# VectorE's order in a recurrence channel, a written table of filler places, and the FFN convolution in five groups

### What is the reference?

```python
def rglru_direction(xc, wa, ba, wx, bx, lam, h0, reverse):
    r = jax.nn.sigmoid(block_diag(xc, wa, ba).astype(F32))
    i = jax.nn.sigmoid(block_diag(xc, wx, bx).astype(F32))
    log_a = -RG_C * r * jax.nn.softplus(-lam.astype(F32))
    a = jnp.exp(log_a)
    u = jnp.sqrt(-jnp.expm1(2.0 * log_a)) * (i * xc)
    a_cum, u_cum = lax.associative_scan(_lin_combine, (a, u), reverse=reverse, axis=1)
    h = a_cum * h0[:, None, :] + u_cum
...
# trunk_layer
    h = rmsnorm(x, p["norm1_g"]) * (1 + sc1) + sh1
    z = h @ p["w_in"]
    zx, zg, zf, zc, zs, zgate = jnp.split(z, SPLIT_POINTS, axis=-1)
    xc = dwconv1d(zx, p["lru_conv_w"], p["lru_conv_b"], LRU_PAD).astype(F32)
    y_a = (jax.nn.gelu(zg) * (h_f + h_b).astype(dt)) @ p["lru_out"]
    yf = jnp.fft.fft2(zf4, axes=(1, 3), norm="ortho").real.astype(dt)
...
    uf = h2 @ p["ffn_up"]
    uf = dwconv2d(uf.reshape(B, grid_rows, GRID_W, 2 * D_FF), p["ffn_conv_w"], p["ffn_conv_b"])
    ff_a, ff_v = jnp.split(uf, 2, axis=-1)
    x = x + g2 * ((jax.nn.gelu(ff_a) * ff_v) @ p["ffn_down"])
```

### What was edited?

The change has four parts.

1. **VectorE's order in a channel.** `scan` is split: `gated` is the multiplication with the root, `scan` keeps the recurrence. In channel c VectorE now does, in a row, `recurrences(l, c - 1)`: gated and scan of F, gated and scan of B, gated of P. Then come `pad_x(l, c + 1)`, gate_in F, the latent sum of c-1, gate_in B, the context scan of c-1, gate_in P, the context sum, and last the fillers of all five places.
2. **The table.** `fillers`, TAIL, PLACES and the dealing `shares` are gone. WINDOW says for each channel which filler stands at which of the five places ("zf.00" is group 0, block 0), and the tail has 8 fillers (was 14).
3. **ScalarE takes one of the two banks of `st1`.** The mark `ut` becomes `ut0` (VectorE) and `ut1` (ScalarE); st2p and st2 wait for both. The order of the weight queue follows the table.
4. **The FFN convolution.** `ffn_conv` becomes `ffn_taps`: the 9 taps of a latent block are done as 5 and 4 (80 and 64 matmuls) with one up tile between, and two of the four up tiles of block 1 move ahead into the gaps.

```diff
+WINDOW = """
+0: zf.00 | zf.01 | mod.4 | st1.00 zf.02 st1.01 | st1.02 zf.10
+1: zf.11 | zf.12 | mod.5 | st2p.0 st1.10 zf.20 st1.11 | st1.12 zf.21
...
+6: zb.00 | zb.01 zb.02 | mod.9 mod.10 | zb.10 zb.11 | zb.12 zb.20
+7: zb.21 | zb.22 zb.30 | mod.11 | zb.31 zb.32 za.00 za.01 | za.02 za.10
+tail: za.11 za.12 za.20 za.21 za.22 za.30 za.31 za.32
+"""
...
             def ffn_up_conv(l):
                 for q in range(12):
                     if q:
-                        ffn_conv(l, q - 1, 0)
+                        ffn_taps(l, q - 1, 0, 0, 3)
                     if q < 11:
                         up(l, q, 0, (0, 1))
                     if q:
-                        ffn_conv(l, q - 1, 1)
+                        ffn_taps(l, q - 1, 1, 0, 5)
                     if q < 11:
-                        up(l, q, 0, (2, 3))
+                        up(l, q, 0, (2,))
+                    if q:
+                        ffn_taps(l, q - 1, 1, 5, 9)
+                    if q < 11:
+                        up(l, q, 0, (3,))
                     if l == 0:
                         mod_group(1, q)
+                    if q < 11:
+                        up(l, q, 1, (0,))
                     if q:
-                        ffn_conv(l, q - 1, 2)
+                        ffn_taps(l, q - 1, 2, 0, 5)
                     if q < 11:
-                        up(l, q, 1, range(4))
+                        up(l, q, 1, (1,))
+                    if q:
+                        ffn_taps(l, q - 1, 2, 5, 9)
+                    if q < 11:
+                        up(l, q, 1, (2, 3))
                         up(l, q, 2, range(4))
...
+                elif name == "st1":
+                    out = utP[:, 2:4, :] if b == 0 else utS[:, g, 4 * b - 2:4 * b, :]
...
+                    w.wait_ge(("u_ps", l, g, b, 1))
+                    h.activation(out=out, in_=ps[:, bankF("u", l, g, b, 1), :].rearrange("p (a n) -> p a n", a=2),
+                                 func=AF.Copy).then_inc(*M.up("ut1", l, g, b))
+                    PF4.free(("ut1", l, g, b), "u", l, g, b, 1)
...
+            def recurrences(l, c):
+                for u in ("F", "B"):
+                    gated(l, c, u)
+                    scan(l, c, u)
+                gated(l, c, "P")
+
...
                 for c in range(8):
-                    for s in (0, 1):
-                        if c:
-                            scan(l, c - 1, UNITS[s])
-                        gate_in(l, c, UNITS[s])
+                    if c:
+                        recurrences(l, c - 1)
+                        if c < 7:
+                            pad_x(l, c + 1)
+                    gate_in(l, c, "F")
+                    if c:
+                        lru_sum(l, c - 1, 1)
+                    gate_in(l, c, "B")
+                    if c:
+                        scan(l, c - 1, "P")
+                    gate_in(l, c, "P")
+                    if c:
+                        lru_sum(l, c - 1, 0)
+                    for s in range(5):
                         for f in SHARES[l][c, s]:
                             filler(l, f)
```

More of the change, by code:

```diff
@@ L186, in grid_borders @@
     return [p[:, :, 0:1], p[:, :, 257:258], s[:, 0:18:17, :], s[:, 1:17, 0:1], s[:, 1:17, 65:66]]
[L189 to L205, removed]
-    return out
@@ L209, with table @@
-TAIL = 14
-PLACES = (8, 8, 10, 10, 10)
-def shares(l):
[L215 to L227, removed]
+def table(text):
+    out = {}
+    for line in text.strip().splitlines():
+        c, places = line.split(":")
+        for s, place in enumerate(places.split("|")):
+            fs = []
+            for word in place.split():
+                name, at = word.split(".")
+                fs.append((name, int(at), 0) if name in ("mod", "st2p") else (name, int(at[0]), int(at[1])))
+            out["tail" if c == "tail" else (int(c), s)] = fs
+    return out
@@ L230 @@
+"""
+def shares(l):
+    return {k: [f for f in fs if l == 0 or f[0] != "mod"] for k, fs in table(WINDOW).items()}
 SHARES = [shares(l) for l in range(DEPTH)]
@@ L406, in program @@
             if l_ == 0:
[L407 removed]
+                for g_ in (4, 5, 6):
                     q_std(("mod", 0, g_), w_mod[0], g_ * 512)
[L409 to L411 removed]
+            q_std((l_, "dftc", 0), dftc_d, 0)
+            q_std((l_, "dfts", 0), dfts_d, 0)
+            if l_ == 0:
+                q_std(("mod", 0, 7), w_mod[0], 7 * 512)
+            q_std((l_, "dftc", 1), dftc_d, 512)
+            q_std((l_, "dfts", 1), dfts_d, 512)
+            if l_ == 0:
+                for g_ in (8, 9):
+                    q_std(("mod", 0, g_), w_mod[0], g_ * 512)
+            for g_ in (6, 5):
+                q_std((l_, "in", g_), w_in[l_], g_ * 512)
             if l_ == 0:
@@ L699, in up, with ffn_taps @@
                     WS.free(("up_ps", l, q, 3, b), l, "up", q)
-            def ffn_conv(l, q, b):
+            def ffn_taps(l, q, b, t0, t1):
                 dg = dgs[DG.slot("ff", l, q)]
[L703 to L706, removed]
                 taps = FFN_TAPS[3:6] if b == 0 else FFN_TAPS
[L708 to L711, removed]
+                o = 3 if b == 0 else 0
+                if t0 == 0:
+                    w.wait_ge(("dg", "ff", l, q))
+                    for p in range(4):
+                        w.wait_ge(("ff_pad%d" % (p % 2), l, q, p, 0 if b == 0 else 2))
+                    for r in range(4):
+                        take_l("cv", l, q, r, b)
+                bs = [rows(b, ps[:, bankL("cv", l, q, r, b), :]) for r in range(4)]
+                i = conv(bs, dg[:, o + t0:o + t1, :], lambda p, tap: grid(fpad[p], b, *tap), taps[t0:t1], t0 == 0,
+                         t1 == len(taps))
+                if t1 == len(taps):
+                    i.then_inc(*M.up("cv_ps", l, q, b))
+                    if b == 2:
+                        DG.free(("cv_ps", l, q, 2), "ff", l, q)
             def ffn_up_conv(l):
@@ L1196, in gate_in, with gated @@
                         h.tensor_tensor(out=sS[d], in0=a, in1=a, op=ALU.mult).then_inc(*M.up("a2s", l, c, u, d))
+            def gated(l, c, u):
+                for d in ((0, 1) if u == "P" else (int(u == "B"),)):
+                    n = 2 * (c % 2) + d
+                    i, s = (iP[n], sP[d]) if u == "P" else (iS[n], sS[d])
+                    w.wait_ge(("ix", l, c, u, d))
+                    w.wait_ge(("s", l, c, u, d))
+                    h.tensor_tensor(out=i, in0=i, in1=s, op=ALU.mult).then_inc(*M.up("uin", l, c, u, d))
             def scan(l, c, u):
```

57 lines of the change are left out of this document (23 added, 34 removed).

### What did one profiled run look like?

One profiled execution on the slowest core, in us unless ns is written; L12 is line 12 of the kernel. 1 busy time (PEld: TensorE's weight loads), 2 busy tenths in 40 slices (PEclk: granted clock), 3 DMA queues, 4 the chain that ended last, 5 costly groups with the idle time before them and its releaser, 6 DMA issues.

```text
span 2540.3 us, 49900 instructions; the slowest of 8 cores (2529.1 to 2540.3 us)
## 1 busy us (share of the span) xinstructions
PE 2233.5 (88%) x20360; PEld 1004.2 (40%) x20360; DVE 1136.0 (45%) x1488; ACT 955.0 (38%) x1386; POOL 227.4 (9%) x327
## 2 busy tenths in 40 slices
PE   1876869999999899998989686799999999999997
PEld 0333323344444444454433232233444444444443
DVE  2267784118455422331143778611465562222215
ACT  3575771233323422221155667423332252222211
POOL 1011120000001111110001111000000010101000
PEclk9997879999999999998999888899999999999899
DMA  9646451232633554544463133112235342322222
GB/s 203 91 53 79 57 83 20 35 51 34 150 51 50 70 82 68 85 68 53 79 122 48 19 38 50 24 29 50 34 51 134 50 67 35 47 39 31 35 29 100
DMA packets 162927, 158.56 MB, mean 62 GB/s; under 512 B 27920, under 2 KB 144016, under 8 KB 162704
## 3 DMA queue, kind: packets, MB, share of 16 engines
q0 software_dynamic: 146480, 123.05, 34.2%
q1 hardware_dynamic: 16224, 32.31, 3.8%
HBM read 265.79 MB, written 12.62 MB: 110 GB/s over the span
## 4 chain that ended last, share of the span: by engine, by line
PE 74%; DVE 8%; issue 8%; ACT 7%; DMA 2%; DVEq 0%; POOL 0%; ACTq 0%; POOLq 0%
PE ps L486 42%; PE ps L739 9%; PE ps L499 7%; PE ps L625 7%; PE ps L678 2%; DMA ws<-w_mod 2%; PE ps L530 1%; DVE X L1204 1%; PE ps L546 1%; DVE AM L1172 1%; DVE AM L1267 1%; PE ps L479 1%; DVE X L1191 1%; DVE X L1211 1%; ACT AM L916 1%
## 5 line engine op out<-in xcount | busy, mean ns | idle before, releaser
L486 PE MATMUL ps<-hT,ws 128*128 128x512 bf16 x5184 | 1205.8, 387 | 71.8 <-ACT AM L936 19.4
L486 PEld LDWEIGHTS ps<-hT,ws 128*128 128x128 bf16 x5184 | 504.8, 99 | 723.0 <-issue 165.2
L945 ACT ACTIVATE AM<-ps,dpl 128x512 f32<-128x512 f32 x192 | 131.9, 688 | 484.0 <-PE ps L486 466.3
L625 PE MATMUL ps<-AM,ws 128*128 128x512 bf16 x960 | 239.0, 380 | 0.0
L739 PE MATMUL ps<-AM,ws 128*128 128x512 bf16 x1056 | 233.3, 383 | 2.0 <-ACT AM L1018 2.0
L1331 DVE CAST AM<-ps 128x512 bf16<-128x512 f32 x132 | 91.2, 692 | 275.5 <-PE ps L486 275.5
L1018 ACT ACTIVATE AM<-ps,ppt 128x512 f32<-128x512 f32 x132 | 83.7, 685 | 238.1 <-PE ps L499 238.1
L1340 DVE SCALAR_TENSOR_TENSOR AM<-ps,ppt,AM 128x512 bf16<-128x512 f32 x132 | 93.0, 746 | 178.4 <-ACT AM L1018 178.4
L499 PE MATMUL ps<-AM,dg 32*32 32x512 bf16 x7680 | 135.9, 393 | 36.8 <-issue 26.9
L1008 ACT ACTIVATE AM<-ps 128x512 bf16<-128x512 f32 x132 | 79.0, 600 | 231.4 <-PE ps L486 231.4
L823 ACT ACTIVATE AM<-X 128x512 bf16<-128x512 f32 x120 | 71.4, 624 | 224.2 <-DVE X L1369 162.9
(11 more groups left out here) (123 smaller groups left out, 2114.0 us busy)
## 6 DMA issues: line engine op xcount, KB each, us to landing
ws<-w_in POOLq DMA_DIRECT2D x32, 1024.0 KB, 12.7
ws<-w_mod POOLq DMA_DIRECT2D x24, 1024.0 KB, 11.2
ws<-ffn_up POOLq DMA_DIRECT2D x22, 1024.0 KB, 9.3
X<-xS SPq DMA_DIRECT2D x4, 2048.0 KB, 21.7
ws<-ffn_down POOLq DMA_DIRECT2D x8, 1024.0 KB, 9.4
xkeep<-X SPq DMA_DIRECT2D x3, 2048.0 KB, 7.2
X<-xkeep SPq DMA_DIRECT2D x3, 2048.0 KB, 22.3
X<-xP SPq DMA_DIRECT2D x2, 2048.0 KB, 17.0
```

The lines of the kernel that those rows point to most:

```text
L486: i = h.matmul(out, lhsT=ws[:, k, jj * 128:(jj + 1) * 128], rhs=hT[:, k, cols(b)], start=k == 0, stop=k == 7)
L625: i = h.matmul(ps[:, i_, :], lhsT=lhs, rhs=rhs, start=k == 0, stop=k == nk - 1)
L945: h.activation(out=tgs[s], in_=ps[:, bankF("g", l, br, m, b), :], func=AF.Tanh, bias=dcol(l, "hbg", br * 8 + m, 1), scale=0.5).then_inc(*M ...
```

### How long did it take before?

| what | value |
|---|---|
| median of the 3 runs shown | 2706.37 us (2550.9 to 2719.22) |
| the profiled execution | 2541.91 us |
| its span, slowest core | 2540.3 us |
| TensorE busy | 2233.5 us, 88% of the span |
| VectorE busy | 1136.0 us, 45% |
| ScalarE busy | 955.0 us, 38% |
| granted TensorE clock, mean over the core | 0.947 |

### What was expected?

The recurrence windows were taken as a loop of waits with no engine full. From the profiled 2541.9 us, 75.7 for the windows and 12.9 for the FFN came off, giving 2453 us, range 2405 to 2530.

### What happened to the run time?

Faster: a run takes 4.6% less time than it did.

The changed kernel takes 2429.91 us (median of 4 runs, 2425.74 to 2433.35). The ratio to the kernel before is 0.9542, 95% interval 0.9526 to 0.9558, so it is 4.6% faster. The forecast was 2453 us, range 2405 to 2530. (The median of before is 2628.64 us on this count, because some of its runs were disturbed; the ratio is taken from undisturbed runs on both sides.) The spans of the two profiled executions, 2540.3 and 2427.7 us, differ by 112.6 us.

The account below looks back on a forecast made before the run.

Parts of the forecast that it names:

- What closes the loop: Recurrence windows: ScalarE's squares wait for VectorE's product with the root (4.15 us), and for place 2 fillers (5.57 us).
- Channels 0 to 3, 27.4 us each: Recurrence windows: ScalarE's chain, filler hand-over and bank wait sum as 12.0 + 2.6 + 9.2 + 1.9 + 1.7.
- rival (a): Windows: TensorE waits for banks of mod and st1 from VectorE's late fillers, channels 0 to 5 unchanged; 2494 us, chance 0.24.
- Channels 4 and 5, 27.2 us each: Recurrence windows: TensorE sets the pace, 25.3 to 27.1 us; 27.2 taken from channel 5 of before.
- Channel 6, 24, and the last part, 45.5: Window's end: channel 6 set by ScalarE, 23.6, say 24 us; after it channel 7 with the tail, 45.5, before 54.6.
- The allowance of 8 us for each layer and 3 for modulations: Windows: 1 us per channel for small hand-overs, 3 us in layer 0, raising 233.5 to 244.5 and 241.5 us.
- ScalarE's half of st1 at nothing: Windows: twelve casts per layer, 8.3 us, leave VectorE; ScalarE has room, so no gain of its own was counted.
- The FFN, -12.9 us: FFN convolution, both layers: splits cost 12.0 us at 0.30 each and give back 24.9 us of gaps and slow clock.
- Rival (b): FFN: gaps bound to the code's place in memory move along, the split only costs, +12.0 us; 2478 us, chance 0.13.
- Rival (c): Windows: VectorE enters its channel over 2 us late, recurrences come in series, channels take 8.7 us more; 2581 us, chance 0.10.

Follow-up runs that it names:

- the other table: Changed kernel with st2.10 between st1.30 and st1.31 in channel 3 and zb tiles moved earlier in channels 6 and 7; 0.9535, again 0.9523, to the kernel before.
- the kernel with the load held back: Kernel before, FFN unsplit; in layer 1, q below 7, GpSimd holds the next up-weight load until TensorE has done conv(q, b = 2); ratio 0.9979 (0.9926 to 1.0032).

### Why was the prediction right, and where it was off?

Direction and size held: -88.6 us were forecast, and the two profiled executions differ by 112.6. The steps one by one:

- **What closes the loop.** Both causes named were there. I had not said that they are in series, so that one alone is worth 42 us (the order) or nothing (the table), and that most of the 95 us of the windows comes only when both are gone. The two kernels with one part each show this. ScalarE's squares wait for VectorE nowhere in layer 0's window, as forecast.
- **Channels 0 to 3, 27.4 us each.** Measured in layer 0: 27.5, 27.3, 27.7, 30.2. Three are right to 0.3 us. In channel 2 (186.24 to 213.90) the terms can be read one by one: 12.3 us from unit F to the end of the exps, 11.6 from the squares to the end of lru_x, 3.9 from there to the next unit F, against 12.0, 11.8 and 3.6. But TensorE's own path is as long there, because its convolutions of channels 0 to 2 run at the slow clock (4.25 to 5.28 us and not 2.76), which the sum doesn't have: from the convolution at 196.14 to the next unit F it has one wait, of 0.4 us. That this path is no longer than ScalarE's is luck. The fourth channel carries the wait of 5.8 us for a bank behind the modulation add, the mechanism of rival (a). The sum had no such term, and the other table, which puts a product into that place, brings channel 3 to 27.6 us in layer 0.
- **Channels 4 and 5, 27.2 us each: too much, 24.1 and 24.5 measured.** This is the largest miss of a term. I took channel 5 of before as the pattern, with its convolution at the slow clock. In the changed kernel the product of 16 matmuls stands between units B and P. TensorE is then idle for less before the convolution (from unit F to the convolution 9.4 us and not 10.6), and it stays at the full clock: 2.6 us and not 4.4. I had put the 25.3 us without slow clock as the lower bound, and the truth lay below it.
- **Channel 6, 24, and the last part, 45.5.** Measured 25.9 and 45.4 in layer 0, and 24.0 and 48.4 in layer 1 (unit F at 1474.78 and 1498.80, the end at 1547.21). Their sums are 1.8 and 2.9 us more than forecast.
- **The allowance of 8 us for each layer and 3 for modulations** wasn't needed: the sum without it, 233.5 us, is what both windows took (232.6 and 233.9). That it fits so well is luck: in layer 0 channel 3's extra wait and the last two terms are 4.6 us over, and channels 4 and 5 are 5.8 us under. The step that was off is thus the allowance together with the slow clock in channels 4 and 5, a matter of size. The windows had been forecast at 240 to 246 us and unit F every 26 to 29 us; both ranges were too high, with 24.1 to 30.2 us for unit F in layer 0.
- **ScalarE's half of st1 at nothing.** Near: 3 to 5 us.
- **The FFN, -12.9 us: too little, -23.2 by the stages and -1.0% by the kernel with this part alone.** The cost of the splits was right: 0.30 us each was worked out, and two cost 0.61 us against a group with both runs at full pace. So the step that was off is what the splits give back: 24.9 us were put down, and 23.2 + 12.0 = 35.2 is what they gave by the stages. Of the missing 10 us, 7.7 are gaps that the profile puts at the up tiles behind a convolution (7.3 and 2.1 us before, 1.7 after); the sum had counted only those inside the convolution. The forecast of issue gaps in it below 12 us in all and none of 3 us was missed closely: 13.2 us, two of them 3.4 and 4.1. The drain at a change of tiling mode that TensorEngine Tiling (Array Packing) in the Trainium skill states ("Key Properties") is at most the 0.30 us of a split.
- **Rival (b)** fell: ratio 0.990 against its 1.005. By the kernel with the load held back, the place of the gaps is indeed bound to the code, as (b) had it, but not their length. The prediction put the packet of code at the gap's end; it stands 0.5 us into the gap, at 2165.5 us, and 2.5 us ahead of its end. Runtime: NRT & Kernel Launch in the Trainium skill ("Instruction fetch mechanics") has the cost of a block's crossing mostly hidden. In the runs of 32x32 matmuls and at the up tiles behind them it isn't: gaps of 0.3 to 5.0 us are seen there.
- **Rival (c)** did not come about. VectorE entered channel 4 at 235.25 us, 8.9 us ahead of unit F, did its casts of zx by 245.5, and then itself waited 1.7 us for ScalarE's tanh. The slack was smallest in channel 6, where TensorE waited 0.8 us in layer 0 and 2.1 us in layer 1 for a cast of zx.

### What carries over to other kernels?

When a wait is short, look at what its engine did just before: two causes in series on one engine hide each other, and a trial of one change alone (here the table, ratio 1.0003) says nothing against it. A schedule worked out from the rows of one channel came within 1 us of 233, though by misses of up to 6 us that cancel; so compare it channel by channel and not by its total. Where one engine eats many short instructions in a row, put a few long ones between them, or keep a heavy load away from them. Price such a change against a group that runs at full pace throughout: one without a gap row can still hold a slow run.

### What did the runs show of the hardware that was not expected?

Code for TensorE can arrive too late: in runs of 144 matmuls of 32x32, about 15 ns each, there are gaps of 2.98 us beside a weight load and 0.5 us at the same matmul without one, and some of 1.1 us with no load near. In twelve such gaps of three kernels TensorE goes on 2.2 to 2.7 us behind a packet of code. Setting 8 matmuls of 128x512 into a run of 32x32 ones costs 0.30 us beyond their own time (0.61 us for two).

A convolution of 12 matmuls behind a gap of 1.69 us ran at the slow clock (4.44 us), and one behind a gap of 1.49 us at the full one (2.76 us); what differed besides was a product of 16 matmuls, whose end lay 5.6 us ahead of the first convolution and 2.5 us ahead of the second. The gap alone doesn't decide: behind 2.18 us the convolution of channel 0 took 2.76 us in the kernel before (at 142.04) and 5.28 us in the changed one (at 142.25). What does is not settled by these rows.
